# Hybrid decoder layer on eight cores: the gated-convolution products of the input projection move between the attention batches, and attention is grouped by residue of 4

**Profile.** The page is one execution under the profiler, slowest core; times in us unless marked ns, Lnnn a source line. Parts: engine busy times, 40 slices in busy tenths (PEclk is TensorE's granted clock), DMA queues, the critical chain, the costliest instruction groups (busy, mean ns, idle before and its releaser), DMA issues.

```text
span 1123.8 us, 21451 instructions; the slowest of 8 cores (1114.7 to 1123.8 us)
## 1 busy us (share of the span) xinstructions
PE 1053.4 (94%) x7744; PEld 621.9 (55%) x7744; DVE 679.9 (61%) x1139; ACT 569.1 (51%) x848; POOL 230.9 (21%) x220
## 2 busy tenths in 40 slices
PE   2897999999888977999999999999999999999996
PEld 1454566668656654655555555555555555555553
DVE  0563633543798877764466689888888888113334
ACT  2443434333788877545465376666666666012111
POOL 1432222110032132000000024444444444100000
PEclk9998999999999879999999999999999999999998
DMA  8894532215600047913000003222222223902223
GB/s 186 195 219 170 151 90 73 51 29 141 179 3 3 3 77 171 229 50 57 1 1 2 1 1 57 38 38 39 38 38 38 39 38 51 156 1 60 61 61 119
DMA packets 28262, 83.10 MB, mean 74 GB/s; under 512 B 2176, under 2 KB 16640, under 8 KB 25344
## 3 DMA queue, kind: packets, MB, share of 16 engines
q0 software_dynamic: 9744, 35.68, 19.6%
q1 hardware_dynamic: 18416, 46.06, 13.0%
HBM read 104.82 MB, written 12.58 MB: 104 GB/s over the span
## 4 chain that ended last, share of the span: by engine, by line
PE 83%; DVE 5%; DMA 4%; ACT 4%; issue 3%; POOL 0%; SPq 0%; DVEq 0%; ACTq 0%; POOLq 0%
PE psall L453 60%; PE psall L757 14%; PE psall L602 5%; PE psall L574 3%; DVE e_sb L1162 2%; ACT e_sb L898 2%; PE psall L535 2%; DMA w_in<-w_in 1%; DMA xs<-xb 1%; DMA V<-vscr 1%; DVE hN L1069 1%; DVE acc L1146 1%; PE psall L746 1%; ACT acc L852 0%; DVE kT L1069 0%
## 5 line engine op out<-in xcount | busy, mean ns | idle before, releaser
L453 PE MATMUL psall<-hf,wup 128*128 128x412 bf16 (+1 forms) x1760 | 308.3, 336 | 0.1
L453 PEld LDWEIGHTS psall<-hf,wup 128*128 128x128 bf16 x1760 | 170.4, 97 | 137.7 <-issue 0.5
L1412 POOL TENSOR_TENSOR act<-tg,tv 128x410 bf16<-128x410 f32 (+1 forms) x110 | 116.2, 1057 | 313.0 <-ACT tg L1021 313.0
L453 PE MATMUL psall<-hN,w_in 128*128 128x384 bf16 (+3 forms) x1152 | 170.3, 309 | 0.9 <-DMA w_in<-w_in 0.9
L757 PE MATMUL psall<-act,wdn 128*128 128x410 bf16 (+1 forms) x880 | 158.9, 336 | 0.0
L453 PEld LDWEIGHTS psall<-hN,w_in 128*128 128x128 bf16 x1152 | 112.7, 98 | 56.3 <-issue 1.6
L757 PEld LDWEIGHTS psall<-act,wdn 128*128 128x128 bf16 x880 | 85.7, 97 | 67.9 <-issue 0.5
L1033 ACT ACTIVATE tv<-psall,vecs 128x410 f32<-128x410 f32 (+1 forms) x110 | 76.3, 694 | 64.2 <-PE psall L453 64.2
L898 ACT ACTIVATE e_sb<-psall 128x1024 bf16<-128x1024 f32 x96 | 94.7, 1022 | 17.9 <-PE psall L535 16.6
L1290 DVE SCALAR_TENSOR_TENSOR tv<-psall,vecs,tv 128x410 f32<-128x410 f32 (+1 forms) x110 | 70.7, 643 | 47.3 <-ACT tv L1033 47.3
L1069 DVE SCALAR_TENSOR_TENSOR hN<-xs,vecs,rstd 128x384 bf16<-128x384 f32 (+2 forms) x72 | 51.3, 778 | 74.2 <-ACT rstd L776 74.2
(11 more groups left out here) (126 smaller groups left out, 1312.4 us busy)
## 6 DMA issues: line engine op xcount, KB each, us to landing
wup<-w_up POOLq DMA_DIRECT2D x22, 512.0 KB, 5.2
xs<-xb SPq DMA_DIRECT2D x7, 1536.0 KB, 11.7
yT<-xres SPq DMA_DIRECT2D x16, 410.0 KB, 4.4
w_in<-w_in POOLq DMA_DIRECT2D x6, 1024.0 KB, 13.4
wdn<-w_down POOLq DMA_DIRECT2D x8, 704.0 KB, 14.7
xres<-xT SPq DMA_DIRECT2D x3, 1640.0 KB, 18.9
xs<-xb SPq DMA_DIRECT2D x4, 1024.0 KB, 5.3
V<-vscr SPq DMA_DIRECT2D x2, 2048.0 KB, 12.6
```

Of the source, the lines that this page charges most:

```text
L453: m = t.matmul(out, lhsT=lhsT, rhs=rhs, start=i == 0, stop=i == len(pairs) - 1)
L1412: g.tensor_tensor(out=act_of(j, q)[:, 0:n], in0=tg[i % 3][:, 0:n], in1=tv[i % 3][:, 0:n], op=ALU.mult).then_inc(s_ab, 1)
```

**Old kernel.**

| | us |
|---|---|
| time, median of 3 runs | 1125.4 (1124.4 to 1148.26) |
| profiled execution: span of the slowest core, core 5 | 1123.8 |
| spans of all eight cores | 1114.7 to 1123.8 |
| TensorE (PE) busy | 1053.4 (94%) |
| VectorE (DVE) busy | 679.9 (61%) |
| ScalarE (ACT) busy | 569.1 (51%) |
| GpSimd (POOL) busy | 230.9 (21%) |
| chain that ended last | PE 83%, DVE 5%, DMA 4%, ACT 4%, issue 3% |

**Reference program.**

```python
def hybrid_mixer(h, rel_bias, w_in, w_short_conv, g_attn_out, g_conv_out, w_out):
    proj = h @ w_in                                  # 1024 -> 6 x 512
    q, k, v, gate_b, gate_c, x_in = jnp.split(proj, ...)
    # 8 heads x 64; every head: softmax over t - j*d, j = 0..128, for (window, d) = (128,1), (512,4), (2048,16)
    branches = [dilated_window_attention(qh, kh, vh, rel_bias, w, d) for (w, d) in DILATED_PATTERNS]
    ...                                              # merged by their softmax denominators
    attn = num / den
    conv = gate_b * causal_dwconv(gate_c * x_in, w_short_conv)
    mixed = jnp.concatenate([rms_norm(attn, g_attn_out), rms_norm(conv, g_conv_out)], axis=-1)
    return mixed @ w_out

x = x + hybrid_mixer(rms_norm(x, g_mix), ...)
x = x + memory_cross_attention(rms_norm(x, g_xattn), rms_norm(mem, g_mem), ...)   # 4 heads, 256 tokens
x = x + conv_ffn(rms_norm(x, g_ffn), w_up, w_ffn_conv, b_ffn_conv, w_down)        # d_ff 2816
return rms_norm(x, g_final)
```

**Modification.** The products for B, C and X leave the own blocks. The normed own blocks stay in SBUF (hown), and the 60 products (four output chunks, five blocks of up to 412 positions, three inputs) are put, one or two at a time, between the logits of the next round of attention batches and the values of the present one. Attention is ordered by residue of 4: four rounds of dilation 1 leave their weights in one buffer for a head pair, and each residue's group of dilations 1, 4 and 16 is then summed in one pair of PSUM banks, so that the additions in SBUF go; ScalarE makes the reciprocal from PSUM and VectorE multiplies. Values are stored and loaded back by head pair, in two sets of buffers. VectorE scales all eight chunks of a norm, and GpSimd keeps only its transfers until the feed-forward network. The weights for B, C and X are loaded after the projections, and the load of one weight of cross-attention may start one head pair earlier.

```diff
+OWN = [(2044, 388), (2432, 384), (2816, 384), (3200, 384), (3584, 256), (3840, 256)]
+MAXN = 388
 NVST = 8
+H0, NH = 2044, 2052
+CB = [(2044, 412), (2456, 410), (2866, 410), (3276, 410), (3686, 410)]
+NCB, CBW = 5, 412
...
+    w_bcx_d = din("w_bcx", [4 * 128, 3 * 8 * 128])
...
-    vscr = nc.dram_tensor("vscr", [4096, 512], BF16, kind="Internal").ap()
+    vscr = nc.dram_tensor("vscr", [4 * 4096, 128], BF16, kind="Internal").ap()
...
+    hown3 = v3(sb("hown", 75008, 8 * NH, BF16), 8)
...
+    V16 = [v3(sb(f"V16_{i}", 134656 + 18432 * i, 32 * 128, BF16), 32) for i in range(2)]
+    V4 = [v3(sb(f"V4_{i}", 142848 + 18432 * i, 22 * 128, BF16), 22) for i in range(2)]
+    V1 = [v3(sb(f"V1_{i}", 148480 + 18432 * i, 18 * 128, BF16), 18) for i in range(2)]
...
+    p1 = sb("p1", 179712, 2 * 16 * 256, BF16)
+    rec = [sb(f"rec{i}", 199168 + 2048 * i, 512) for i in range(2)]
...
-    def normed(k):
-
-        return memn if k == "m" else hN[k % 2][:, 0:8 * BL[k][3]]
+    def normed3(k):
+        if k == "m":
+            return memn3
+        n = BL[k][3]
+        if BL[k][0] == "o":
+            return hown3[:, :, BL[k][2] - H0:BL[k][2] - H0 + n]
+        return v3(hN[k % 2][:, 0:8 * n], 8)
...
-        gs = [(what, oc) for oc in range(4) for what in "BCX"]
         if i == 0:
-            return ([("sq", "m")] + vs + [("st", "m"), ("ln", "m"), ("h", "m")] + ks + [("sq", j + 1)] + qs
-                    + [("st", j + 1), ("ln", j + 1), ("h", j + 1)] + gs)
+            return ([("sq", "m")] + vs + [("st", "m"), ("ln", "m"), ("h", "m")] + [("sq", j + 1)] + ks
+                    + [("st", j + 1), ("ln", j + 1), ("h", j + 1)] + qs)
...
+        return [("sq", j + 1)] + vs + [("st", j + 1), ("ln", j + 1)] + m[0:1] + ks + [("h", j + 1)] + qs + m[1:2]
...
+    S_BANK, F_BANK, O_BANK = [0, 1, 2, 3], [4, 5], [6, 7]
...
+    batches, rounds, group_of = [], [], {}
+    def new_round(group, made):
+        rounds.append(list(range(len(batches), len(batches) + len(made))))
+        group_of[len(rounds) - 1] = group
+        batches.extend(made)
     for hp in range(4):
...
+        u1 = [[unit(1, 0, 2048 + 128 * i, "full", 8 * i)] for i in range(15)]
+        u1.append([unit(1, 0, 3968, "own", 120), unit(1, 0, 1920, "prev", 0)])
+        for k in range(4):
+            new_round(None, [dict(hp=hp, kind="1", no=2 * k + b_, units=u1[4 * k + 2 * b_:4 * k + 2 * b_ + 2]) for b_ in range(2)])
+        ux = [unit(1, 0, 1920, (0, 2)), unit(1, 0, 1792, (2, 2))]
         for k, r in enumerate((2, 3)):
...
+            ux += [unit(4, r, 384, (4 + k, 1), k), unit(4, r, 256, (6 + k, 1), k)]
+        ux += [unit(16, 14 + k, 0, (8 + k, 1), k) for k in range(2)]
+        new_round((hp, "x", True), [dict(hp=hp, kind="x", no=0, units=[ux])])
+        for r in range(4):
+            u4 = [[[unit(4, r, 512, "full", 0)], [unit(4, r, 640, "full", 32)]],
+                  [[unit(4, r, 768, "full", 64)], [unit(4, r, 896, "own", 96), unit(4, r, 384, "prev", 0)]]]
+            new_round((hp, r, False), [dict(hp=hp, kind="4", no=r, units=u) for u in u4])
+            u16 = [[[unit(16, 4 * k + r, 128, "own", k), unit(16, 4 * k + r, 0, "prev", k)] for k in (2 * b_, 2 * b_ + 1)]
+                   for b_ in range(2)]
+            new_round((hp, r, True), [dict(hp=hp, kind="16", no=r, units=u) for u in u16])
...
+    conv_units = [(oc, j) for oc in range(4) for j in range(NCB)]
+    bcx_items = [(what, oc, j) for oc, j in conv_units for what in "CXB"]
+    bcx_no = {it: g_ + 1 for g_, it in enumerate(bcx_items)}
+    N_BCX, N_CV = len(bcx_items), len(conv_units)
+    FILL_END = N_RD - 5
+    twice = [R for R in range(FILL_END) if group_of[R] is not None and group_of[R][1] != "x" and not group_of[R][2]]
+    twice = twice[0:N_BCX - 2 - FILL_END]
+    fill_of, left_ = {}, bcx_items[2:]
+    for R in range(FILL_END):
+        take_ = 1 + (R in twice)
+        fill_of[R], left_ = left_[0:take_], left_[take_:]
+    assert not left_
+    prod_at, taps_at = {}, {}
+    for oc, j in conv_units:
+        at = {what: -1 for what in "CXB"}
+        for R in fill_of:
+            for what, oc_, j_ in fill_of[R]:
+                if (oc_, j_) == (oc, j):
+                    at[what] = R
+        taps_at.setdefault(at["X"] + 1, []).append((oc, j))
+        prod_at.setdefault(max(at["X"] + 2, at["B"] + 1), []).append((oc, j))
...
+        def bcx(what, oc, j):
+            g_ = bcx_no[what, oc, j]
+            b = take(F_BANK[(g_ - 1) % 2])
+            t0, n = CB[j]
+            pe.wait_ge(d_wb[oc % 2], 16 * (oc // 2 + 1))
+            w3 = wb3[oc % 2][:, 8 * "BCX".index(what):8 * "BCX".index(what) + 8, :]
+            run(bank(b, n), [(w3[:, kc, :], hown3[:, kc, t0 - H0:t0 - H0 + n]) for kc in range(8)]).then_inc(s_bg, 1)
+            m = cv_no[oc, j]
+            free[b] = {"B": (s_cv1, m), "C": (s_c1, m), "X": (s_u1, m)}[what]
...
+        def qk(R):
             pe.wait_ge(s_ea1, n_ev["act"])
             pe.wait_ge(s_ed1, n_ev["dve"])
...
+            for i, n in enumerate(rounds[R]):
+                bt = batches[n]
+                for h in range(2):
+                    take(S_BANK[2 * i + h])
+                for ui, us in enumerate(bt["units"]):
+                    for u in us:
+                        for h in range(2):
+                            rows = slice(64 * h, 64 * h + 64)
+                            m = t.matmul(part_cols(u, bank(S_BANK[2 * i + h], 256, 256 * ui)),
+                                         lhsT=kT[bt["hp"]][rows, cols(u["r"] + u["d"] * u["m0"], u["d"], 128)],
+                                         rhs=queries(bt, u)[rows], start=True, stop=True)
+                m.then_inc(s_qk, 1)
+                for h in range(2):
+                    free[S_BANK[2 * i + h]] = (s_e, n + 1)
+        def av(R):
+            hp, r, last = group_of[R]
+            num, den = bank(O_BANK[0], 512), bank(O_BANK[1], 512)
+            opened = r != "x" and last
+            if not opened:
+                for b in O_BANK:
+                    take(b)
+            V = {1: V1[hp % 2], 4: V4[hp % 2], 16: V16[hp % 2]}
+            pe.wait_ge(s_p, rounds[R][-1] + 1)
             pe.wait_ge(s_vini, 1)
...
+            pe.wait_ge(d_v1[hp % 2], 16 * (hp // 2 + 1))
+            pe.wait_ge(d_v4[hp % 2], 32 * (hp // 2 + 1))
+            if r == "x" or last:
+                pe.wait_ge(d_v16[hp % 2], 32 * (hp // 2 + 1))
+            def pair(out_of, lhs_of, p_of, end=False):
+                for h in range(2):
+                    m = t.matmul(out_of(h), lhsT=lhs_of(h), rhs=p_of(h), start=not opened, stop=end)
+                return m
+            def values(u):
+                tile, own = key_tile(u["d"], u["r"], u["m0"])
+                return lambda h: V[u["d"]][:, tile, 64 * h:64 * h + 64]
+            own_of, ctx_of = (lambda h: ones[:, 0:64]), (lambda h: flags)
+            if r == "x":
+                p_ = e_sb[e_slot[rounds[R][0]]]
+                us = batches[rounds[R][0]]["units"][0]
                 for k, u in enumerate(us):
...
+                    c0, w = u["part"]
+                    p_of = lambda h: p_[:, 10 * h + c0:10 * h + c0 + w]
+                    end = k == len(us) - 1
+                    for out, lhs in ((num, values(u)), (den, ctx_of)):
+                        m = pair(lambda h: out[64 * h:64 * h + 64, u["i0"]:u["i0"] + w], lhs, p_of, end)
                     opened = True
+                m.then_inc(s_av, 1)
+                return
+            num3, den3 = v3(num, 4), v3(den, 4)
+            if not last:
+                p4 = p1.rearrange("p (h u c) -> p h u c", h=2, u=16)
+                head = lambda x: (lambda h: x[64 * h:64 * h + 64])
+                for i in list(range(0, 15, 2)) + list(range(1, 15, 2)):
+                    pair(head(num3[:, :, 8 * i:8 * i + 16]), values(unit(1, 0, 2048 + 128 * i, "full")),
+                         lambda h: v3(p4[:, h, i, 64 * r:64 * r + 64], 4))
+                    if i == 0:
+                        pair(head(den3.rearrange("p k (u x) -> p u k x", x=16)), own_of,
+                             lambda h: p4[:, h, 0:16:2, 64 * r:64 * r + 64].rearrange("p u (k x) -> p u k x", k=4))
+                        opened = True
+                pair(head(den3[:, :, 8:120].rearrange("p k (u x) -> p u k x", x=16)), own_of,
+                     lambda h: p4[:, h, 1:15:2, 64 * r:64 * r + 64].rearrange("p u (k x) -> p u k x", k=4))
+                for out3, lhs in ((num3, values(unit(1, 0, 3968, "own"))), (den3, own_of)):
+                    pair(head(out3[:, :, 120:128]), lhs, lambda h: v3(p4[:, h, 15, 64 * r:64 * r + 64], 4)[:, :, 0:8])
+                for out3, lhs in ((num3, values(unit(1, 0, 1920, "prev"))), (den3, ctx_of)):
+                    pair(head(out3[:, :, 0:8]), lhs, lambda h: v3(p4[:, h, 15, 64 * r:64 * r + 64], 4)[:, :, 8:16])
+            for b_, n in enumerate(rounds[R]):
+                p_ = e_sb[e_slot[n]]
+                for ui, us in enumerate(batches[n]["units"]):
```

(258 more changed lines are left out.)

444 lines of the change are left out of this document (113 added, 331 removed).

**After the run.** New time over old: 0.9913, so faster.

| | before | after |
|---|---|---|
| time, median | 1124.9 us | 1113.9 us |
| ratio after to before, 95% interval | | 0.9913 (0.9899 to 0.9926) |
| span of the slowest core, profiled | 1123.8 us | 1111.2 us |
| TensorE busy | 1053.4 us | 1032.3 us |
| first logits start | 291.5 us | 206.2 us |

The change gains 11 us where 52 were forecast. Attention starts 85 us earlier and ends 10 us earlier: it has become 75 us longer. The medians are of all four executions of either kernel, while ratios and comparisons go by the fast ones alone: one of the four was slow (1148.3 and 1250.1 us), as was one of two of the later kernel with products ahead and a second pair of banks (1203.9 us).

What follows compares the result with a forecast made beforehand. TensorE was taken to bound the projections, nothing at its peak in attention. Projections and attention: 201 + 172 = 373 against 418 us, 45 less; some 5 more gives 1125 - 50 = 1075, rounded to 1073 us, range 1046 to 1102.

Steps and rivals of the forecast that it cites:

- main term: Projections of the own blocks: moving products B, C and X out takes about 84 us off TensorE, ending near 206 us.
- The further 5 us: Start of the projections: some 5 us earlier still, since the first values waited 11.4 us for GpSimd.
- Busy times: Attention after the change: ScalarE about 130 us, VectorE about 150 us (weighing 77, convolutions 60, and 16 divisions).
- Attention's length: Attention with the products put into its gaps: estimated at 172 us, against 128 us before.
- the estimate for the bad overlap: Attention: engines do not overlap fully, with one round of lookahead and one pair of banks for sums; hence 172 us.
- the strongest way to the other side: Attention: short transfers and the single bank pair make rounds serial, about 225 us; kernel 1126 us or little above; slower: 0.05.
- rounded down for a busier TensorE: Whole kernel: 1075 us lowered to 1073 us for the clock that a busier TensorE keeps.
- the earlier weights: Besides the 45 us: earlier weight load and absent last GpSimd steps give some 5 us.

**Why the prediction missed.**

The forecast was 1073 us, 1046 to 1102; measured are 1113.9 us, against 1124.9 before. The direction was right, the size not.

**Main cause.** Attention grew by 75 us, from 134 to 209, where the forecast allowed 44, from 128 to 172. The new order sums every group in one pair of PSUM banks, and the pair is free for the next group only when ScalarE has made the reciprocal and VectorE has divided. Each of the 16 full divisions writes every 16th bf16 position and takes 2.33 us. With the division written side by side (its results at other positions) and nothing else changed, it takes 0.69 us, attention 192 us and the kernel 1094.4 us, ratio 0.975 to the kernel before where the change has 0.9913. So 17 of the 31 us too much are shown to be the division's stepped write on that chain. The rest is read from the trace and no run isolates it: TensorE is busy for 176 of the 209 us, and still for 176 of the 192.

**The order by itself.** With all products moved ahead of attention, the new order takes 194 us (in two profiled executions); the old order took 134. So the new order is slower by itself, and the products did not spoil a good one. With the products ahead, a second pair of banks brings the 194 down to 155 us with the division as slow as it was, the short division to 160, both to 145. How much of the growth in the change is the order's and how much the products' these runs do not settle, as the clock fell when the products were gone (below).

**Projections: right in the main term.** Taking the products B, C and X out was to bring the end of the projections 84 us forward. The first logits moved from 291.5 to 206.2 us, 85 us. The further 5 us, for a first product that no longer waits for GpSimd, were lost: it started 4.7 us earlier (17.31 for 22.01), but the keys then waited 6.3 us for their weights and began no earlier than before.

**Busy times: right, and not the limit.** The forecast gave VectorE 150 us and ScalarE 130 in attention; they were busy for 152 and 129. That VectorE's sum came out is in part luck, as two errors about cancel: weighing was busy for 62 us where 77 were forecast (0.69 us each for 0.83, as no GpSimd divisions run beside it now), and the 16 divisions took 37 us where some 13 were left for them, at a price that was read from no row.

**Attention's length: the step that failed.** The sum gave attention 172 us, 22 above its busiest engine, VectorE with 150, as an estimate for engines that overlap badly. It took 209. TensorE's own attention was not priced, and with the products TensorE needs 176 us, more than the whole 172. The estimate for the bad overlap was also too small: TensorE stands idle for 33 us in the stage, 14.6 of them for the division, 5.6 for the first output product and 5.0 for exponentials. Within a head pair a group mostly repeats every 9.4 us: reciprocal, division of 2.34 us, values, logits, a product and the last values follow each other on three engines, and TensorE, with two more products under the division, is busy for 8.65 of 9.39 us. The forecast named the single pair of banks and gave it, as the strongest way to the other side, 225 us of attention; 209 came out, nearer to that than to the 172 that carried the sum.

The Trainium skill, Advanced Engine Details and Errata, section Memory Cachelines, states that SBUF has lines of 16 bytes and that a different line with each access costs a penalty. The runs here agree: with the same PSUM operand and reciprocals, 512 results at a step of 32 bytes take 2.33 us, side by side 0.69 us. Other steps were not tried.

**What TensorE itself needs.** A product of eight matrix products on 410 columns recurs in about 1.48 us (two in 2.95), 89 us for 60 where the forecast had 84; so some 87 of the 176 us are attention's own (an estimate). In three groups of the first head pair TensorE is busy for 26.1 of 28.2 us in the changed kernel and for all of 25.9 us with the short division: there its own work sets the time. That this is what keeps the kernel with the short division at 1094 and not at 1073 us was not isolated by a run.

**The clock.** The forecast rounded down for a busier TensorE. The granted clock over attention did rise, from 0.89 to 0.98. Without products it is 0.74, and the values of a group, at 1.2 GHz for most of it, take 2.8 to 3.7 us where the changed kernel takes 2.0, about 22 us more in 15 groups (an estimate). The 194 us of attention alone contain this, so the 15 us between 194 and 209 are not the price of the products; what they would cost beside an attention at full clock was not measured.

**After attention.** 5 us were forecast from the earlier weights; the rest of the kernel is 2 us shorter (698.7 to 696.5 us).

**Open.** With the products ahead, a second pair of banks and the short division, attention alone still takes 11 us more than the old order (145 for 134). Three differences are seen in the traces, all untried as causes: TensorE waits 21 us for exponentials ahead of logits (13 in the old order), it waits 3.9 us for the first output product, which now stands in the last head pair's rounds, and its granted clock is 0.81 (0.89 in the old order).

**What to carry to other kernels.**

Before filling an engine's gaps, ask what makes them: an order with one accumulator pair has a chain of read-out steps between two groups, and work put into the gaps hid only part of it here (TensorE's wait for the division was 38 us without the products and still 15 with them). Price each step of that chain from a row with the same access pattern, since the division written at a step cost here three times what it cost side by side. Add up what the nearly full engine itself needs in the merged stage, as no overlap can bring the time under that. And time the re-ordered stage without the work that fills it, with an eye on the granted clock, which may fall when the work is gone.

**What the runs showed of the hardware.**

A VectorE multiplication of 512 float32 from PSUM into bf16 takes 2.33 us at a step of 32 bytes and 0.69 us side by side. An addition of 1024 elements whose PSUM operand has a step of 512 bytes took 1.22 us in the kernel before, as did a copy without that step: no cost of the step is seen, though the two operations differ.

In the kernel before, a VectorE multiplication of 128x1024 bf16 took 0.68 to 0.69 us while GpSimd computed nothing, and 1.36 to 2.26 us beside GpSimd's multiplications.

With TensorE busy for 127 of 195 us, in stretches between waits of up to 3.4 us, its granted clock was 0.74; with the 60 products between the same batches it was busy for 176 of 209 us at 0.98.
